# Input loads regrouped by chunk, two query chunks multiplied early, and the attention work of three engines put in another order

**Profiler page.** One profiled execution on the slowest core, in us unless ns is written; L12 is line 12 of the kernel. 1 busy time (PEld: TensorE's weight loads), 2 busy tenths in 40 slices (PEclk: granted clock), 3 DMA queues, 4 the chain that ended last, 5 costly groups with the idle time before them and its releaser, 6 DMA issues.

```text
span 278.7 us, 3612 instructions; the slowest of 8 cores (277.2 to 278.7 us)
## 1 busy us (share of the span) xinstructions
PE 267.9 (96%) x1376; PEld 222.2 (80%) x1376; DVE 171.2 (61%) x236; ACT 146.7 (53%) x246; POOL 17.4 (6%) x40
## 2 busy tenths in 40 slices
PE   6899999999999999999999999999999999999990
PEld 6878778887887888888888888888888888888880
DVE  1787978698996665655664655565566276560303
ACT  4885388777726865454644544544545354630000
POOL 2002000223041200000000000000000000000101
PEclk9999999999999999999999999999999999999999
DMA  6998999860627487556465646646555656400012
GB/s 162 304 332 285 313 342 330 275 219 31 213 90 225 152 265 212 203 164 215 152 208 176 221 151 189 194 165 208 189 188 166 213 160 218 152 0 0 14 64 75
DMA packets 15745, 51.78 MB, mean 186 GB/s; under 512 B 2160, under 2 KB 2288, under 8 KB 15728
## 3 DMA queue, kind: packets, MB, share of 16 engines
q1 hardware_dynamic: 15568, 51.29, 57.3%
q10 hardware_dynamic: 160, 0.26, 0.3%
HBM read 50.50 MB, written 1.05 MB: 185 GB/s over the span
## 4 chain that ended last, share of the span: by engine, by line
PE 87%; DMA 4%; DVE 3%; SPq 2%; issue 1%; ACT 1%; POOL 1%; DVEq 0%; POOLq 0%; ACTq 0%
PE V L906 11%; PE V L908 11%; PE V L907 11%; PE S L906 10%; PE S L908 10%; PE S L907 9%; PE Z L908 6%; PE Z L906 6%; PE Z L907 6%; DMA w_raw<-weights 4%; DVE ropeB L638 1%; PE KH L1100 1%; SPq L233 1%; DVE ropeA L632 1%; PE T L1100 1%
## 5 line engine op out<-in xcount | busy, mean ns | idle before, releaser
L625 DVE TENSOR_TENSOR w_lo<-w_raw,w_hi 128x1024 fp32r<-128x1024 f32 x77 | 93.3, 1223 | 54.3 <-ACT w_hi L367 54.2
L367 ACT ACTIVATE w_hi<-w_raw 128x1024 fp32r<-128x1024 f32 x77 | 80.3, 1058 | 52.2 <-PE V L908 33.8
L906 PE MATMUL S<-w_hi,h2T_hi 128*128 128x512 f32 x96 | 38.1, 397 | 0.0
L908 PE MATMUL S<-w_hi,h2T_lo 128*128 128x512 f32 x96 | 37.5, 391 | 0.0
L907 PE MATMUL S<-w_lo,h2T_hi 128*128 128x512 f32 x96 | 37.4, 390 | 0.0
L907 PE MATMUL V<-w_lo,h2T_hi 128*128 128x512 f32 x80 | 31.2, 390 | 0.0
L908 PE MATMUL V<-w_hi,h2T_lo 128*128 128x512 f32 x80 | 31.2, 390 | 0.0
L906 PE MATMUL V<-w_hi,h2T_hi 128*128 128x512 f32 x80 | 31.2, 389 | 0.0
L906 PEld LDWEIGHTS S<-w_hi,h2T_hi 128*128 128x128 f32 x96 | 18.0, 188 | 4.0 <-issue 0.3
L908 PEld LDWEIGHTS S<-w_hi,h2T_lo 128*128 128x128 f32 x96 | 18.0, 188 | 3.8
L907 PEld LDWEIGHTS S<-w_lo,h2T_hi 128*128 128x128 f32 x96 | 18.1, 188 | 3.5
(11 more groups left out here) (221 smaller groups left out, 444.7 us busy)
## 6 DMA issues: line engine op xcount, KB each, us to landing
w_raw<-weights SPq DMA_DIRECT2D x86, 512.0 KB, 3.6
w_raw<-kv_weights SPq DMA_DIRECT2D x4, 256.0 KB, 7.4
xtok<-x_tok SPq DMA_DIRECT2D x2, 512.0 KB, 16.8
xrest<-x_rest SPq DMA_DIRECT2D x3, 320.0 KB, 8.0
postm<-post_mix SPq DMA_DIRECT2D x1, 512.0 KB, 13.0
postf<-post_ffn SPq DMA_DIRECT2D x1, 512.0 KB, 17.3
out<-y SPq DMA_DIRECT2D x2, 256.0 KB, 2.1
xfirst<-x_first SPq DMA_DIRECT2D x1, 332.0 KB, 4.0
```

The lines of the kernel that those rows point to most:

```text
L367: ins = e.activation(w_hi[s][:, :], w_raw[s][:, :], ACT.Copy)
L625: e.tensor_tensor(w_lo[s][:, :], w_raw[s][:, :], w_hi[s][:, :].bitcast(F32), ALU.subtract).then_inc(w_split, 1)
L906: e.matmul(out_ap, lhi, rhi, start=start, stop=False)
L908: return e.matmul(out_ap, llo, rhi, start=False, stop=stop)
```

**Old kernel.**

| | before |
|---|---|
| time, median of 3 runs | 280.53 us (280.17 to 281.01) |
| span of the profiled execution, slowest core | 278.7 us |
| spans of the 8 cores | 277.2 to 278.7 us |
| TensorE (PE) busy | 267.9 us, 96% |
| VectorE (DVE) busy | 171.2 us, 61% |
| ScalarE (ACT) busy | 146.7 us, 53% |
| DMA, mean over the span | 186 GB/s |
| mean granted TensorE clock, slowest core | 0.998 of full speed |

**Task.**

```python
h = rms_norm(x, norm_mix_pre)
z = h @ w_in            # columns: q (8x64) | k (2x64) | v (2x64) | sgu u (512) | sgu v (512)
q = apply_rope(z[..., :o1]...);  k = apply_rope(z[..., o1:o2]...);  v = z[..., o2:o3]
a_out = window_sink_attention(q, k, v, attn_sinks)     # window of 128, one sink per head
g_in = gelu(z[..., o3:])
s_out = spatial_gating(g_in[..., :512], g_in[..., 512:], ...)
mix = concat([rms_norm(a_out), rms_norm(s_out)]) @ w_out
x = x + rms_norm(mix)
x = x + rms_norm(swiglu(rms_norm(x), w_gate, w_up, w_down))
```

**Patch.** x of a chunk and the k/v weights of that chunk lie side by side in one array, so that one load brings both; the first two chunks come alone and the other six in pairs. Between the first two chunks' loads the two halves of the first q piece are loaded. TensorE multiplies q chunks 0 and 1 right behind k/v chunks 0 and 1, and q chunks 2 to 7 after all of k/v. q chunks 0 to 3 are split one by one. The x squares and their sums keep their number and are put elsewhere in the lists; `sum_x` comes after q chunk 3 instead of 2. There are 16 in place of 19 idle transposes at the start. VectorE rotates both q tiles back to back ahead of two splits of sgu v's weights; the turns of q come after sgu v chunks 2 and 3 (before: 1 and 2), with the scores of tile 0 behind the second turn. ScalarE splits the last sgu v piece ahead of both copies of q. Nothing of the computation is changed.

```diff
--- before.py
+++ after.py
@@ -184,9 +186,13 @@
         return slice(c * P, (c + 1) * P)
 
     def xT(k):
-        if k < 2:
-            return xfirst[:, NGAIN + k * XW:NGAIN + (k + 1) * XW]
-        return xrest[k // 2 - 1][:, k % 2 * XW:(k % 2 + 1) * XW]
+        return xrest[:, k - 1, 0:XW] if k else xfirst[:, NGAIN:NGAIN + XW]
+
+    def kv_raw(k):
+        return xrest[:, k - 1, XW:XKV] if k else xfirst[:, NGAIN + XW:NGAIN + XKV]
+
+    def xkv_landed(k):
+        return xkv_in[k if k < 2 else 1 + k // 2], 16
 
     def gain(i):
         return xfirst[:, i:i + 1]
@@ -228,20 +234,19 @@
                     e.wait_ge(*used(p - RING))
                 e.dma_start(w_raw[slot(p)][:, :], weights[p - Q0, :, :]).then_inc(w_in[slot(p)], 16)
 
-            def load_kv(h):
-                w = half(h % 2)
-                e.dma_start(w_raw[h // 2][:, w], kv_weights[h, :, :]).then_inc(kv_in[h], 16)
-
-            def load_x(i):
-                if i:
-                    e.dma_start(xrest[i - 1][:, :], x_rest[i - 1, :, :]).then_inc(xT_in[i], 16)
-                else:
-                    e.dma_start(xfirst[:, :], x_first).then_inc(xT_in[0], 16)
-
-            for h in range(4):
-                load_x(h)
-                load_kv(h)
-            for p in range(Q0, V0):
+            def load_q_half(i):
+                e.dma_start(w_raw[slot(Q0)][:, half(i)], weights[0, :, half(i)]).then_inc(q_in[i], 16)
+
+            def load_pair(i):
+                e.dma_start(xrest[:, 2 * i - 1:2 * i + 1, :], x_rest[i - 1, :, :, :]).then_inc(xkv_in[1 + i], 16)
+
+            e.dma_start(xfirst[:, :], x_first).then_inc(xkv_in[0], 16)
+            load_q_half(0)
+            e.dma_start(xrest[:, 0, :], x_second).then_inc(xkv_in[1], 16)
+            load_q_half(1)
+            for i in range(1, KD // 2):
+                load_pair(i)
+            for p in range(Q0 + 1, V0):
                 load_piece(p)
             e.dma_start(cs[:, :, :], rope).then_inc(cs_in, 16)
             for p in range(V0, U0):
@@ -340,21 +345,20 @@
         @block.scalar
         def _(e):
             def x_hi(k):
-                e.wait_ge(xT_in[k // 2], 16)
+                e.wait_ge(*xkv_landed(k))
                 e.activation(hx_hi[:, k, :], xT(k), ACT.Copy, scale=gain(k)).then_inc(x_hi_done, 1)
 
             def kv_hi(k):
-                w = quarter(k % 4)
-                e.wait_ge(kv_in[k // 2], 16)
-                e.activation(w_hi[k // 4][:, w], w_raw[k // 4][:, w], ACT.Copy).then_inc(kv_hi_done, 1)
-
-            def q_first_hi():
-                e.wait_ge(*loaded(Q0))
-                e.activation(w_hi[slot(Q0)][:, half(0)], w_raw[slot(Q0)][:, half(0)],
-                             ACT.Copy).then_inc(q_first_hi_done, 1)
-
-            def q_second_hi():
-                e.activation(w_hi[slot(Q0)][:, half(1)], w_raw[slot(Q0)][:, half(1)], ACT.Copy).then_inc(w_hi_done, 1)
+                e.wait_ge(*xkv_landed(k))
+                e.activation(w_hi[k // 4][:, quarter(k % 4)], kv_raw(k), ACT.Copy).then_inc(kv_hi_done, 1)
+
+            def q_hi(k):
+                s, w = slot(Q0 + k // 2), half(k % 2)
+                if k < 2:
+                    e.wait_ge(q_in[k], 16)
+                else:
+                    e.wait_ge(*loaded(Q0 + k // 2))
+                e.activation(w_hi[s][:, w], w_raw[s][:, w], ACT.Copy).then_inc(q_hi_done, 1)
 
             def split_hi(p):
                 e.wait_ge(*loaded(p))
@@ -486,31 +490,21 @@
             e.activation(squares[:, 0:1], eps[:, 0:1], ACT.Copy).then_inc(table_loaded, 1)
             x_hi(0)
             kv_hi(0)
+            q_hi(0)
+            square_x(0)
             x_hi(1)
             kv_hi(1)
-            square_x(0)
+            q_hi(1)
             square_x(1)
-            x_hi(2)
-            kv_hi(2)
-            x_hi(3)
-            kv_hi(3)
-            square_x(2)
-            square_x(3)
-            x_hi(4)
-            kv_hi(4)
-            x_hi(5)
-            kv_hi(5)
-            x_hi(6)
-            x_hi(7)
-            kv_hi(6)
-            kv_hi(7)
-            square_x(4)
-            q_first_hi()
-            q_second_hi()
-            square_x(5)
-            split_hi(Q0 + 1)
-            square_x(6)
-            square_x(7)
+            for k in range(2, KD, 2):
+                x_hi(k)
+                kv_hi(k)
+                x_hi(k + 1)
+                kv_hi(k + 1)
+                square_x(k)
+                square_x(k + 1)
+            q_hi(2)
+            q_hi(3)
             split_hi(Q0 + 2)
             split_hi(Q0 + 3)
             values()
@@ -518,10 +512,10 @@
             split_hi(V0 + 1)
             split_hi(V0 + 2)
             keys()
+            split_hi(V0 + 3)
             queries(0)
+            queries(1)
             mask_ahead()
-            split_hi(V0 + 3)
-            queries(1)
             split_hi(U0)
             exps(0)
             split_hi(U0 + 1)
@@ -797,30 +785,23 @@
 
             x_lo(0)
             kv_lo(0)
+            q_lo(0)
             x_lo(1)
             kv_lo(1)
             add_x(1)
-            x_lo(2)
-            kv_lo(2)
-            x_lo(3)
-            kv_lo(3)
-            add_x(2)
-            x_lo(4)
-            kv_lo(4)
-            x_lo(5)
-            kv_lo(5)
-            x_lo(6)
-            x_lo(7)
-            kv_lo(6)
-            kv_lo(7)
-            add_x(3)
-            add_x(4)
-            q_first_lo()
-            q_second_lo()
-            add_x(5)
-            split_lo(Q0 + 1)
-            add_x(6)
-            add_x(7)
+            q_lo(1)
+            for k in range(2, KD, 2):
+                x_lo(k)
+                kv_lo(k)
+                x_lo(k + 1)
+                kv_lo(k + 1)
+                if k < KD - 2:
+                    add_x(k)
+                    add_x(k + 1)
+            q_lo(2)
+            q_lo(3)
+            add_x(KD - 2)
+            add_x(KD - 1)
             split_lo(Q0 + 2)
             mean_x()
             split_lo(Q0 + 3)
@@ -829,11 +810,11 @@
             split_lo(V0)
             split_lo(V0 + 1)
             rope_q(0)
+            rope_q(1)
             split_lo(V0 + 2)
-            rope_q(1)
+            split_lo(V0 + 3)
             negate_sinks()
             maxima(0)
-            split_lo(V0 + 3)
             maxima(1)
             split_lo(U0)
             probs_copy(0)
@@ -918,15 +899,16 @@
 
                 per = PIECE // n
                 p, w = p0 + k // per, slice(k % per * n, (k % per + 1) * n)
+                alone = p0 == Q0 and k < Q_ALONE
                 if p0 == 0:
                     e.wait_ge(x_split, k + 1)
                     e.wait_ge(kv_hi_done, k + 1)
-                elif p == Q0 and k == 0:
-                    e.wait_ge(q_first_hi_done, 1)
-                elif k % per == 0 or p == Q0:
+                elif alone:
+                    e.wait_ge(q_hi_done, k + 1)
+                elif k % per == 0:
                     piece_ready(p)
                 s = slot(p)
-                finer = p0 == 0 or (p0 == Q0 and k == 0)
+                finer = p0 == 0 or alone
                 if finer:
 
                     for t in tiles:
@@ -1113,25 +1095,27 @@
 
 
             e.wait_ge(pool_consts, 4)
-            for _ in range(19):
+            for _ in range(16):
                 e.transpose(T7[:, 0:P], ident[:, :], ident[:, :])
 
+            q_banks = [S34[:, t, :] for t in range(TILES)]
             for k in range(KD):
                 z_step(KVZ, 0, 2 * KVW, (0, 1, HALO), k)
-            q_banks = [S34[:, t, :] for t in range(TILES)]
-            for k in range(KD):
+                if k < 2:
+                    z_step(q_banks, Q0, HALF, range(TILES), k)
+            for k in range(2, KD):
                 z_step(q_banks, Q0, HALF, range(TILES), k)
-                if k == 2:
+                if k == 3:
                     sum_x()
             turn_k()
             v_banks = [V56[:, t, :] for t in range(TILES)]
             for k in range(KD):
                 z_step(v_banks, V0, HALF, range(TILES), k)
-                if k == 1:
+                if k == 2:
                     turn_q(0)
-                if k == 2:
+                if k == 3:
+                    turn_q(1)
                     scores(0)
-                    turn_q(1)
                 if k == 4:
                     scores(1)
                 if k == 6:
@@ -1240,11 +1223,12 @@
         first = c * TOK
         own = before[first:first + XW]
         turn = np.concatenate([np.zeros((CH, 96), np.float32), angles])[first:first + XW]
-        pairs = own.T.reshape(KD // 2, 2, P, XW).transpose(0, 2, 1, 3).reshape(KD // 2, P, 2 * XW)
+        xkv = np.concatenate([own.T.reshape(KD, P, XW), streamed[0].reshape(KD, P, 2 * KVW)], axis=2)
         tiles = [slice(CH, CH + P), slice(CH + P, CH + 2 * P), slice(0, P)]
         in_maps.append(shared | {
-            "x_first": np.ascontiguousarray(np.concatenate([gains, pairs[0]], axis=1)),
```

(37 more changed lines are left out.)

**Forecast.** The prediction took the kernel as bound by TensorE, 96% busy. It summed 0.9 us from an earlier sgu v and 0.6 us from later turns of q to 1.5 us: 280.5 - 1.5 = 279.0 us, range 278.1 to 280.4 us.

**Effect.** Run time went up by 7.1%.

| | before | changed |
|---|---|---|
| median of 4 executions | 280.61 us (280.17 to 281.01) | 300.58 us (300.40 to 300.97) |
| ratio, 95% interval | | 1.0706 (1.068 to 1.0732) |
| profiled execution, time / span of the slowest core | not on record / 278.7 us | 300.71 / 298.7 us |
| spans of the cores | 277.2 to 278.7 us | four at 277.0 to 279.1, four at 297.3 to 298.7 us |
| PE / DVE / ACT busy | 267.9 / 171.2 / 146.7 us | 289.2 / 171.1 / 147.1 us |

What follows compares the result with a forecast made beforehand.

Steps and rivals of the forecast that it cites:

- TensorE bounds, so time saved ahead of it reaches the end.: Whole kernel: TensorE 96% busy, so a microsecond saved ahead of it reaches the end unless a later wait takes it back.
- the chain that can take it back: Before sgu v: k's rotation needs the sum of squares and GpSimd's 1.78 us power; VectorE's first weight split follows.
- The split at 29.28 us: VectorE's split of sgu v's first weights, behind k's rotation; claimed to hold sgu v's product, which starts at 29.42 us.
- The first product starts 0.4 us sooner.: Kernel start: one load for x and k/v starts TensorE about 0.4 us sooner than 6.26 us, after 1.04 us waiting.
- The k/v stage has 2.1 us of holes, 1.5 of them go, and the q product ends 2 us sooner.: k/v stage: 10.7 us against 8.6; two early q chunks fill about 1.5 us of holes, q ends about 2 us sooner.
- The sum of squares comes 0.9 us sooner, and sgu v with it.: Before sgu v: the last x chunk is split later, so the sum and sgu v's start move only 0.9 us sooner.
- The later turns of q save 0.6 us.: Attention: about 0.7 us lost before the two turns of q; turning later saves up to 0.7, counted as 0.6 us.
- The strongest way to the other side: q's loads delay x and the squares end later, 281.5 us.: Front: q loads delay x, power comes 1 us later, two rotations delay sgu v's split another microsecond; slower chance 0.08.

Runs made afterwards that it cites:

- the attention half alone: Kernel before with q tiles rotated back to back, later turns of q, and last sgu v piece split before q's copies; 279.87 us, ratio 0.9964.

**Why the prediction was wrong.**

The main cause of the measured outcome is TensorE's granted clock. In the executions behind the 300.58 us two or four of eight cores had a mean clock of 0.893 to 0.896 where the others had 0.993 or more. The profiled one shows it in time: 0.81 of full clock from 11 to 173 us of the span, with 512-wide products 0.26 us apart, not 0.227. Such cores were 297 to 299 us long, the cores beside them, running the same program, 277 to 279 us. At the medians of the two groups that is 19.6 of the 20 us. The step of the prediction that failed is the one it did not take: it priced every product at the clock of the kernel before (0.998 on its slowest core) and had no term for a lower one.

The runs do not show that the change brings the fall. On two chips that mostly grant full clock, the unaltered changed kernel took 281.25 to 282.22 us in nine of twelve executions and 299.7 to 319.4 us in three, and with 19 idle transposes again 281.3 to 282.0 us in nine of eleven and 300 us in two; the kernel before had four long falls in 54 executions (300.1, 300.1, 313.4 and 319.0 us). Three in twelve against four in 54 is too little to tell the kernels apart, and too much to call them alike. Over all runs behind the first comparison, kernels with the changed loads had a long fall in 11 of 74 executions and kernels with the old loads in 4 of 97 (on the chip that granted 0.92 to all cores, an execution above 310 us is counted as one). If executions are independent, such a split comes by chance about once in 70. So the changed front may raise the rate of falls; no run shows which part of it would. The number of transposes is ruled out as a cause that acts each time: 16 of them in the kernel before gave 280.39 us and no long fall in ten. Why all four executions of the first comparison fell, and none of the kernel before's, stays open: at a rate of one in four, four of four come once in 256. It may lie in the chip or the hour, or in how the front of the kernel loads that chip; this was not told apart.

Without the fall the changed kernel is 0.2% slower (ratio 1.0022, interval 1.0006 to 1.0038), 0.6 us, still not the 1.5 us faster of the forecast; the median span of a core at full clock is 278.8 us against 278.0. Point by point:

- "TensorE bounds, so time saved ahead of it reaches the end." Right for what was saved in the attention half, and what the lower clock cost reached the end too; for the front the prediction itself named the chain that can take it back, and it did. From the sum of squares to the first sgu v product it is 7.85 us in the kernel before and, within 0.25 us on any core, in every variant at full clock: the power on GpSimd (1.78 us), the values, three rotations of k, then VectorE's split of the first sgu v weights. Before, TensorE's own work filled that stretch without a wait (21.57 to 29.42 us on core 0), which hid that the other chain was just as long. The split of those weights, in VectorE's timeline of core 0, first before, then in the changed kernel at full clock:

```profile
28.14 1.22 DVE L625 TENSOR_TENSOR w_lo<-w_raw,w_hi 128x1024 fp32r<-128x1024 f32 x1
```

```profile
29.75 1.22 DVE L613 TENSOR_TENSOR w_lo<-w_raw,w_hi 128x1024 fp32r<-128x1024 f32 x1
```

  It ends 0.06 us ahead of sgu v's first product (29.42 us) before, and as close to it (31.02 us) after. The split at 29.28 us that the prediction read as this one is of the next piece; it ends at 30.50 us, when sgu v's product has begun.
- "The first product starts 0.4 us sooner." It did not: medians of the cores 5.5 us before, 5.7 us in a full-clock execution of the changed kernel. The 6.26 us and the 1.04 us of waiting were those of one core; the eight cores before started between 5.1 and 7.3 us.
- "The k/v stage has 2.1 us of holes, 1.5 of them go, and the q product ends 2 us sooner." This step failed too. The 2.1 us are what the stage took over an ideal 8.6 us (2.0 us at the median of the eight cores), but on the core read TensorE was idle for 1.2 us of it and busy for 9.5 of its 10.7 us. And nothing went: the last q product started at 27.66 us before (27.91 us in a second execution with the old loads) and at 28.16 us in the changed kernel.
- "The sum of squares comes 0.9 us sooner, and sgu v with it." This is the step that failed on the kernel's own account. The sum came 1.9 us later (20.39 to 22.25 us) and sgu v with it (28.24 to 30.11 us). VectorE finished the sum of the squares 0.7 us later (19.73 to 20.41), or 0.4 us later against an execution with the old loads on the same chip (20.02). ScalarE had the last square sooner (17.55 us against 18.20), but VectorE's last split of x ended at 17.86 us, not 13.97, as x comes behind two halves of q, and its last sums stand behind that split and two of q. The other 1.2 us are the place: the sum was moved one q chunk back in TensorE's list, and VectorE's result lay ready 1.7 us before TensorE took it (0.55 us before the change). With the sum put back behind q chunk 2 alone the kernel took 280.44 us, 1.1 us less than the changed one, and sgu v started 1.15 us sooner, and the waits of 0.42 and 0.58 us that TensorE had ahead of sgu v in the changed kernel were gone.
- "The later turns of q save 0.6 us." Right: the attention half alone took 279.87 us against 280.64 (ratio 0.9964, interval 0.9944 to 0.9985), and from sgu v to the turn of the probabilities it is 13.2 us, not 13.9.
- "The strongest way to the other side: q's loads delay x and the squares end later, 281.5 us." Half of that mechanism came: the squares' sum was later, and the power with it by 1.9 us, not 1, mostly by the place of the sum. The second half, two rotations that hold back a split of sgu v for another microsecond, did not; the attention half saved 0.7 us. That executions at full clock took 281.5 us, as this rival said, is in part luck. It was given a small chance, and nothing of it explains 300 us.
- The new loads and the early q products together brought nothing: with the sum of squares back behind q chunk 2, sgu v still started at 28.96 us, 0.7 us later than before (0.5 us later than in the execution with the old loads on the same chip). The early products pay for the loads' order. With those loads and q multiplied after k/v the kernel took 285.8 us, part of it by a granted clock of 0.50 from 10 to 18 us.

**What to carry to other kernels.**

When a change ends 7% off, look at span and granted clock of each core before any wait: cores that run one program and differ by 20 us point at the clock, and a control of the unaltered kernel on another chip is worth more than any edit. Filling holes of the busiest engine gives nothing while a chain over other engines sets the next stage; find where that chain starts (here a sum of 0.7 us on TensorE) and keep it early. Read a hole on all cores before it is priced: the first product of one kernel started between 5.1 and 7.3 us on its eight cores.

**What the runs showed of the hardware.**

- Falls of the clock came in pairs of neighbouring cores: 0 and 1, 2 and 3, 4 and 5, or 6 and 7, often one pair alone (297.8 and 297.2 us of cores 6 and 7 beside six cores at 278 to 280 us). In the deeper falls both pairs of a die were low (0.84, 0.84, 0.82, 0.81 on cores 4 to 7 in an execution of 319.4 us). In the profiled execution it lasted 162 us and ended under full load.
- At 0.81 of the clock a 512-wide product took 0.43 us, not 0.39, and its start-to-start time grew by 15%, less than the 23% that the clock's ratio (1 / 0.81) would give.
- One chip granted about 0.92 on all cores to both kernels, 295.8 us in place of 280.6 for the kernel before.
- With holes of 1.98 and 1.74 us in TensorE's first products the granted clock went to 0.50, which is 1.2 GHz, from 10 to 18 us, and the kernel to 285.8 us.
